# Casts kept out of the turning of the convolution's rows, and expert chunks gathered in thirds

## The edit

1. A cast of a chunk (gate, up, down) can now be issued in thirds. In layer 0's projections one whole chunk behind the last modulation load becomes six thirds, one behind each of the first six loads. The cast in the convolution stage of both layers is gone. The two casts behind the convolution now wait until all of `mixd` has landed. In the dense mixer one chunk less stands at the head, and blocks 1 to 4 issue three and then two thirds in place of three. The 48 chunks stay.
2. The scratch tensor becomes three (gate, up, down), with rows of 8 KB in place of 24 KB. Each chunk is fetched in three gathers with a semaphore each: gate behind the gate product, up behind the up product, down behind the down product. TensorE waits for each third ahead of the product that reads it. The first expert's preloads are cut in three as well.
3. Of the 16 stores into `mixd`, groups 12 to 15 move from SyncE's queue to ScalarE's; the loads of the rotary tables behind them wait for the last `og`.
4. Some 20 semaphores become entries of one counter for each engine that signals them (`pe_step`, `act_step`, `dve_step`); what is waited for stays the same.

```diff
@@ pe_program, expert stage
-            pe.wait_ge(S["wb%d" % c], t)
+            pe.wait_ge(S["wg%d" % c], t)
             if jn >= 2:
                 pe.wait_ge(S["ma"], jn - 2)
...
             x.then_inc(*S["mg"].tick(jn))
+            pe.wait_ge(S["wu%d" % c], t)
...
             o0 = 16 * ncg * 128
+            pe.wait_ge(S["wd%d" % c], t)
             pe.wait_ge(S["ma"], jn - 1)
@@ act_program, convolution
+        ac.wait_ge(S["fs"], l, 1, 1)
+        for g in range(12, CG):
+            a = g % 8 * 16
+            ac.wait_ge(S["cm"], l, g)
+            nc.scalar.dma_start(out=K.mixd[a:a + 16, 1, :, 0:nw], in_=K.og[g][:, 0:nw]).then_inc(*S["mxa"].tick(l, g % 8, by=16))
         for kc in range(2):
-            ac.wait_ge(S["mxd%d" % kc], l, 7)
+            ac.wait_ge(S["mxd%d" % kc], l, 3 if kc else 7)
+            if kc:
+                ac.wait_ge(S["mxa"], l, 7)
@@ pool_program
-    def cast(n):
+    def cast_part(n):
 
         for _ in range(n):
-            q = K.ncast
+            q, i = K.ncast // 3, K.ncast % 3
...
+            r0 = (e * 5 + c) * 128 if c < 5 else e * 128
+            row = (K.wex_d if c < 5 else K.wel_d)[i][r0:r0 + 128, :]
+            sig = S["cast%d" % (e > 0)]
+            if i < 2:
+                p.dma_start(out=row[:, 0:8 * nf].rearrange("p (k f) -> p k f", k=8),
+                            in_=(K.mg_d, K.mu_d)[i][0, e][:, f0:f0 + nf].rearrange("(k p) f -> p k f", p=128)).then_inc(*sig.tick(q, i, by=16))
+            else:
+                p.dma_start(out=row[:, 0:ncg * 1024].rearrange("p (i d) -> p i d", i=ncg),
+                            in_=K.md_d[0, e][f0:f0 + nf, :].rearrange("(i p) d -> p i d", p=128)).then_inc(*sig.tick(q, i, by=16))
+
+    def cast(n):
+        cast_part(3 * n)
...
                 ada_load(0, k + 1, K.adab2, 16, 48, "ada2", (0, k + 1))
-                if k == 6:
-                    cast(1)
+                if k < 6:
+                    cast_part(1)
...
-        po.wait_ge(S["cv"], l, 6)
-        cast(1)
         po.wait_ge(S["cm"], l, 7)
...
+        po.wait_ge(S["mxd0"], l, 7)
+        po.wait_ge(S["mxd1"], l, 3)
+        po.wait_ge(S["mxa"], l, 7)
         cast(2)
...
             if jb == 0:
                 cast(2)
-                po.wait_ge(S["fd"], 16)
-                cast(1)
             else:
...
-                        if k == 0:
-                            cast(1)
+                        cast_part(3 if k == 0 else 2)
...
-    def gather(t, c):
+    def gather(t, c, i):
         if t >= NT:
             return
+        sig = S["%s%d" % (("wg", "wu", "wd")[i], c)]
         if t:
-            po.wait_ge(S["wb%d" % c], t - 1)
+            po.wait_ge(sig, t - 1)
         else:
-            po.wait_ge(S["wp%d" % c])
...
+            po.wait_ge(S["wp%d" % c], 2)
+        n, top = (4096, lim) if c < 5 else (2048, liml)
+        rows = K.wix[:, t, c:c + 1] if c < 5 else K.wil[:, t:t + 1]
+        p.indirect_dma_start(K.wb[c][:, i * n:(i + 1) * n], None, (K.wex_d if c < 5 else K.wel_d)[i][:, :], IOA(ap=rows, axis=0), bounds_check=top, oob_is_err=False).then_inc(*sig.tick(t, by=16))
...
-    for jn in range(NT * NCH):
-        t, c = jn // NCH, jn % NCH
+    for jn in range(NT * NCH + 1):
+        if jn < NT * NCH:
+            po.wait_ge(S["mg"], jn)
+            gather(jn // NCH + 1, jn % NCH, 0)
+            po.wait_ge(S["mu"], jn)
+            gather(jn // NCH + 1, jn % NCH, 1)
+        if jn == 0:
+            continue
+        t, c = (jn - 1) // NCH, (jn - 1) % NCH
         po.wait_ge(S["md"], t, c)
-        gather(t + 1, c)
+        gather(t + 1, c, 2)
@@ sp_program
-        for g in range(CG):
+        for g in range(12):
             kc, a = g // 8, g % 8 * 16
             sp.wait_ge(S["cm"], l, g)
             d(out=K.mixd[a:a + 16, kc, :, 0:nw], in_=K.og[g][:, 0:nw]).then_inc(*S["mxd%d" % kc].tick(l, g % 8, by=16))
+        sp.wait_ge(S["cm"], l, CG - 1)
...
     def preload(c):
-        if c < 5:
-            d(out=K.wb[c][:, 0:12288], in_=K.wsc_d[c * 128:(c + 1) * 128, :]).then_inc(*S["wp%d" % c].tick(by=16))
-        else:
-            d(out=K.wb[c][:, 0:6144], in_=K.wsl_d[0:128, :]).then_inc(*S["wp%d" % c].tick(by=16))
+        r0, n = (c * 128, 4096) if c < 5 else (0, 2048)
+        for i in range(3):
+            w = (K.wex_d if c < 5 else K.wel_d)[i]
+            d(out=K.wb[c][:, i * n:(i + 1) * n], in_=w[r0:r0 + 128, :]).then_inc(*S["wp%d" % c].tick(i, by=16))
```

More of the change, by code:

```diff
@@ L517, in key_turn @@
                     pe.wait_ge(S["dve_step"], "pb", l)
-                mm(ps[0:96, 6, 0:n], permv, sqr[0:96, 2, 0:n], True, True).then_inc(*S["krp"].tick(l, si))
+                mm(ps[0:96, 6, 0:n], permv, sqr[0:96, 2, 0:n], True, True).then_inc(*S["pe_step"].tick("krp", l, si))
             def key_sum():
@@ L524, in key_sum @@
                     x = mm(ps[:, 6, q:q + 1], sqk[:, q * 128:(q + 1) * 128], ones(96, 1), q == 0, q == n // 128 - 1)
-                x.then_inc(*S["krn"].tick(l, si))
+                x.then_inc(*S["pe_step"].tick("krn", l, si))
             def kv_sum():
@@ L596, in conv_sum @@
         def conv_sum(g):
-            pe.wait_ge(S["cyb"], l, g)
+            pe.wait_ge(S["act_step"], "cyb", l, g)
             mm(ps[:, 6, 0:nw], K.bm[:, :], K.ybf[:, g % 4, 0:nw], g == 0, g == CG - 1)
@@ L609, in pe_program @@
             if tc >= 4:
-                pe.wait_ge(S["aba"], l, tc - 4)
+                pe.wait_ge(S["act_step"], "aba", l, tc - 4)
             for kc in range(2):
@@ L618, in pe_program @@
                     x = mm(o, K.uT[:, kc, SEQ + (tc - 8) * 128:SEQ + (tc - 7) * 128], ccsc, True, True)
-            x.then_inc(*S["ab"].tick(l, tc))
+            x.then_inc(*S["pe_step"].tick("ab", l, tc))
         AB, a1k = K.AB, K.a1k
@@ L627, in pe_program @@
             if g == 1:
-                pe.wait_ge(S["aba"], l, ntc - 1)
+                pe.wait_ge(S["act_step"], "aba", l, ntc - 1)
             if g >= 5:
-                pe.wait_ge(S["cyv"], l, g - 5)
+                pe.wait_ge(S["dve_step"], "cyv", l, g - 5)
             pe.wait_ge(S["wt"], l, g)
@@ L648, in pe_program @@
                         x = mm(ps[:, 5, 2 + c:3 + c], AB[:, 4 + sc, c * 256 + 128:c * 256 + 256], altcol, sc == 0, sc == 3)
-                x.then_inc(*S["fq"].tick(l))
+                x.then_inc(*S["pe_step"].tick("fq", l))
         conv_sum(CG - 2)
         conv_sum(CG - 1)
-        pe.wait_ge(S["cyv"], l, CG - 1)
+        pe.wait_ge(S["dve_step"], "cyv", l, CG - 1)
         FB = ((1, 2), (3, 4), (6, 7), (0, 5))
@@ L686, in pe_program @@
                     x = mm(ps[:, bk, 0:256], AB[:, 8 + sc, c * 256 + 128:c * 256 + 256], K.d256[:, sc, 256:512], False, sc == 1)
-                x.then_inc(*S["fx"].tick(l, c))
+                x.then_inc(*S["pe_step"].tick("fx", l, c))
         pe.wait_ge(S["w_out"], l)
-        pe.wait_ge(S["cna"], l, 1)
-        pe.wait_ge(S["cnd"], l)
+        pe.wait_ge(S["act_step"], "cna", l, 1)
+        pe.wait_ge(S["dve_step"], "cnd", l)
         pe.wait_ge(S["fm2"], l, 1, 1)
@@ L695, in pe_program @@
         if not last:
-            pe.wait_ge(S["fxm"], l, 1)
+            pe.wait_ge(S["act_step"], "fxm", l, 1)
         N = prep_count(l)
@@ L860, in router @@
             x = nc.tensor.transpose(ps[:, RBK[st % 3], q4 * 128:(q4 + 1) * 128], K.xT[:, dc, tt * 128:(tt + 1) * 128], identf[:, :])
-        x.then_inc(*S["rtp"].tick(st))
+        x.then_inc(*S["pe_step"].tick("rtp", st))
         for q4 in range(4):
@@ L908, in prep_h @@
                 x = mm(ps[:, 4 + 2 * (t % 2) + half, q * 128:(q + 1) * 128], K.hld[t % 2][:, 0, dc * 128:(dc + 1) * 128], identb, True, True)
-            x.then_inc(*S["hp"].tick(t, half))
+            x.then_inc(*S["pe_step"].tick("hp", t, half))
     prep_h(0)
@@ L1134, in act_program @@
             else:
-                ac.wait_ge(S["krn"], l, si - 1)
+                ac.wait_ge(S["pe_step"], "krn", l, si - 1)
             ac.wait_ge(S["pd"], l, i)
@@ L1151, in act_program @@
             ac.wait_ge(S["dve_step"], "krr", l, si)
-            ac.wait_ge(S["krp"], l, si)
+            ac.wait_ge(S["pe_step"], "krp", l, si)
             square(7, sqr[:, 2, 0:n])
@@ L1165, in act_program @@
                 norm(l, "m", si + 2, 3)
-            ac.wait_ge(S["krf"], l, si)
+            ac.wait_ge(S["dve_step"], "krf", l, si)
             if si > 0:
@@ L1199, in act_program @@
         for tc in range(ntc):
-            ac.wait_ge(S["ab"], l, tc)
-            copy(K.AB[:, tc, :], ps[:, 1 + tc % 4, :], sc_x if tc < 8 else 1.0).then_inc(*S["aba"].tick(l, tc))
+            ac.wait_ge(S["pe_step"], "ab", l, tc)
+            copy(K.AB[:, tc, :], ps[:, 1 + tc % 4, :], sc_x if tc < 8 else 1.0).then_inc(*S["act_step"].tick("aba", l, tc))
         for g in range(CG):
@@ L1220, in act_program @@
         for g in range(CG):
-            ac.wait_ge(S["cdd"], l, g // 4)
+            ac.wait_ge(S["dve_step"], "cdd", l, g // 4)
```

(51 more changed lines are left out.)

12 lines of the change are left out of this document (5 added, 7 removed).

## The program it belongs to

```python
for l in range(DEPTH):
    sx, sc = modulation(c, ada_w[l], ada_b[l]), modulation(c_ctx, ada_w[l], ada_b[l])
    cols = adaln(x, mix_norm_g[l], sx[0], sx[1]) @ w_in[l]      # q, kv, conv and fourier columns
    attn = attend(q(cols), k(cols), v(cols))                    # 8 heads, 2048 x 2304
    conv = silu(layernorm(depthwise(a * sigmoid(g), conv_w[l])))# 256 channels, width 31
    four = real(fft2(cols[fourier]))                            # over positions and 64 channels
    x = x + sx[2] * (concat([attn, conv, four]) @ w_out[l])
    x = x + sx[5] * mixer(adaln(x, ffn_norm_g[l], sx[3], sx[4]))
# layer 0: (silu(h @ wg) * (h @ wu)) @ wd, DFF = 2816; its context tokens as well
# layer 1: top-2 of 8 experts of that form, weighted by the softmax of the two logits
```

## Baseline

| | |
|---|---|
| time, median of 3 runs | 3270.3 us (3268.12 to 3283.18) |
| profiled execution | 3289.76 us |
| its span, slowest core (7) | 3288.7 us |
| spans of the eight cores | 3198.5 to 3288.7 us |
| granted clock of the cores | 0.941 to 0.957 |
| PE / PEld busy | 2847.5 us (87%) / 1934.8 us (59%) |
| DVE / ACT / POOL busy | 1245.7 (38%) / 1249.4 (38%) / 532.1 us (16%) |
| cast DMA, 1024 KB each, gate / up / down | 31.2 / 38.6 / 46.8 us to landing |
| chain of waits | PE 63%, ACT 13%, DMA 10%, issue 7%, DVE 5% |

### One profiled run, no edit

One profiled execution on the slowest core, in us unless ns is written; L12 is line 12 of the kernel. 1 busy time (PEld: TensorE's weight loads), 2 busy tenths in 40 slices (PEclk: granted clock), 3 DMA queues, 4 the chain that ended last, 5 costly groups with the idle time before them and its releaser, 6 DMA issues.

```text
span 3288.7 us, 73030 instructions; the slowest of 8 cores (3198.5 to 3288.7 us)
## 1 busy us (share of the span) xinstructions
PE 2847.5 (87%) x29269; PEld 1934.8 (59%) x29269; DVE 1245.7 (38%) x2495; ACT 1249.4 (38%) x1782; POOL 532.1 (16%) x547
## 2 busy tenths in 40 slices
PE   4877888889979998976887893989898899999998
PEld 2443555544535544443555572878787787788787
DVE  1557655245424435766454152212121122122122
ACT  2545789984101112555898861111111111111111
POOL 0001000101000001001010035222222222222221
PEclk8988989999989999988998995999999999999999
DMA  9379999999976559979999976454544716624411
GB/s 205 79 125 137 102 109 100 110 123 129 139 127 128 105 97 110 124 123 131 113 112 110 107 175 270 122 166 106 159 119 143 232 31 235 231 38 149 114 31 21
DMA packets 242331, 418.08 MB, mean 127 GB/s; under 512 B 47120, under 2 KB 182032, under 8 KB 233616
## 3 DMA queue, kind: packets, MB, share of 16 engines
q0 software_dynamic: 199536, 343.87, 64.0%
q1 hardware_dynamic: 40160, 68.41, 6.6%
q10 hardware_dynamic: 2304, 1.12, 0.1%
HBM read 1107.30 MB, written 187.20 MB: 394 GB/s over the span
## 4 chain that ended last, share of the span: by engine, by line
PE 63%; ACT 13%; DMA 10%; issue 7%; DVE 5%; SPq 1%; POOL 1%; another core or an unknown queue 1%; ACTq 0%; DVEq 0%; POOLq 0%
PE psall L330 62%; ACT pt L960 10%; DMA wb_s<-wsc,wix 7%; DMA xin<-x 1%; POOL hs L2111 1%; DMA xp<-yd 1%; DVE xT L1360 1%; SPq L2196 1%; PE psall L860 1%; DVE ot L1352 1%; DMA qrow<-qrow 0%; SPq L2180 0%; DMA wb_s<-wsc 0%; ACT L960 0%
## 5 line engine op out<-in xcount | busy, mean ns | idle before, releaser
L330 PE MATMUL psall<-hTt,wb_s 128*128 128x128 bf16 x13728 | 826.8, 222 | 57.2 <-DMA wb_s<-wsc,wix 56.2
L330 PEld LDWEIGHTS psall<-hTt,wb_s 128*128 128x128 bf16 x13728 | 805.2, 99 | 108.5 <-issue 68.1
L960 ACT ACTIVATE pt<-psall,rk 128x1024 bf16<-128x1024 f32 (+1 forms) x592 | 603.1, 1098 | 71.0 <-PE psall L330 68.9
L1352 DVE TENSOR_TENSOR aT<-sg,psall 128x512 bf16<-128x512 f32 x234 | 150.5, 643 | 929.8 <-PE psall L330 929.2
L960 ACT ACTIVATE sg<-psall 128x512 f32<-128x512 f32 x234 | 131.7, 563 | 934.0 <-PE psall L330 932.8
L330 PE MATMUL psall<-qp,kp 96*128 96x512 bf16 x1168 | 364.4, 393 | 72.8 <-ACT pt L960 63.8
L330 PE MATMUL psall<-wb_s,aT 128*128 128x512 bf16 x1716 | 408.4, 379 | 0.0
L2123 POOL DMA_INDIRECT wb_s<-wsc,wix x195 | 194.5, 997 | 769.3 <-PE psall L330 714.2
L330 PEld LDWEIGHTS psall<-va,pt 128*128 128x128 bf16 x4640 | 222.2, 100 | 147.2 <-issue 63.4
L330 PE MATMUL psall<-va,pt 128*128 128x65 bf16 x4640 | 251.3, 196 | 43.2 <-issue 28.0
L1360 DVE SCALAR_TENSOR_TENSOR xT<-psall,mod,xT 128x512 f32<-128x512 f32 x320 | 235.4, 749 | 51.4 <-PE psall L330 34.1
(11 more groups left out here) (282 smaller groups left out, 3097.1 us busy)
## 6 DMA issues: line engine op xcount, KB each, us to landing
wsc<-moe_w_gate POOLq DMA_DIRECT2D x40, 1024.0 KB, 31.2
wsc<-moe_w_up POOLq DMA_DIRECT2D x40, 1024.0 KB, 38.6
wsc<-moe_w_down POOLq DMA_DIRECT2D x40, 1024.0 KB, 46.8
wb_s<-wsc SPq DMA_DIRECT2D x5, 3072.0 KB, 18.0
adab<-ada_w POOLq DMA_DIRECT2D x8, 1536.0 KB, 11.8
hs<-zt SPq DMA_DIRECT2D x13, 780.0 KB, 6.1
hld_s<-hs SPq DMA_DIRECT2D x39, 260.0 KB, 3.3
adab<-ada_w POOLq DMA_DIRECT2D x8, 1024.0 KB, 8.2
```

The lines of the kernel that those rows point to most:

```text
L330: return nc.tensor.matmul(o, lhsT=w, rhs=x, start=start, stop=stop)
L960: return nc.scalar.activation(out=o, in_=x, func=f, scale=scale, bias=bias)
L1352: return v.tensor_tensor(out=o, in0=a, in1=b, op=op)
```

## On the chip

Change in run time: +1.4%.

The changed kernel took 1.0145 times the time of the kernel before, 95% interval [1.0097, 1.0194]: it is slower, by about 47 us of 3270. Its ratio rests on two executions, of 3317.5 and 3332.2 us; with most kernels here, the one before included, some executions have half of the chip at a visibly lower TensorE clock, and the ratios leave them out.

A forecast was written before the change was run, and what follows sets the result against it. TensorE's waits were taken to bound two places: for expert weights at expert changes, and for turned rows in the convolution stages. 45 + 18 - 3 = 60 us saved, so 3210 us, between 3178 and 3252.

The forecast's parts named there:

- the 3 us: Layer 0's modulation loads and GpSimd: six cast thirds between the loads and three times as many gathers cost 3 us together.
- The way named as the strongest to the other side: Casts delay modulation loads TensorE waits for, smaller gathers sharing DMA engines land no earlier: about 3290 us; slower given 0.05.
- Expert weights, 45 of 60 us back: Expert stage: gate part asked for 7 to 8 us earlier, products wait for their own third; 45 of 60 us saved.
- the 56.2 us of core 7: Expert stage: TensorE stands 56.2 us for expert weights, in 23 waits; the estimate was 60 us in all.
- Convolution stages, 18 us: Both convolution stages: four of sixteen stores on ScalarE's queue and no cast running save 18 us.
- 4 us of issue and 5 us of landing in a layer: Convolution stage stores: 4 us of issue and 5 us of landing saved in each layer.
- Casts moved, part of the 3 us: Layer 0: six cast thirds between the modulation loads cost time, within 3 us put down jointly with the extra gathers.

## Afterwards

### Why the prediction was wrong

The prediction was 3210 us, faster by 60 us; the kernel became slower by 1.45%. The prediction expected 45 us from the expert stage and 18 us from the convolution stages, and took off 3 us for what the change adds.

**Main cause: the step that failed is the 3 us for "the gathers on GpSimd are three times as many".** Those 3 us were put down for the gathers and the moved casts together, with no row behind them. In fact the additional gathers stop TensorE on part of the chip. On cores 4 to 7 the expert stage grew from 1217.5 to 1317.9 us, while on cores 0 to 3 it shrank from 1203.2 to 1176.1 us; on core 7 TensorE stood 194 times, 102.8 us in all, nearly all inside groups of matmuls that wait for nothing, where it had no such stops before. With the old fetch of one gather for a chunk and the old scratch tensor, and all else of the change kept, the kernel took 0.9872 [0.9818, 0.9926] of the time before, with no gap between the halves. Two more empty gathers for a job, put into the kernel before with its own fetch untouched, brought the stops (299 of them, 163.0 us on core 7) and 3554.5 us at the median, beside 3269.6 us at the least without them; two plain DMAs of 128 rows at the same places brought none and a ratio of 1.0038. So the cause is indirect DMAs at this rate: not bytes, not small packets (two plain DMAs for a job on SyncE's queue made 112,784 of them, more than the changed kernel's 103,952, and took 1.0041 times the time before), not rows out of bounds (with rows in bounds core 1 still had 220 stops, 159.1 us), and not the number of rows (with 16 rows for each gather core 1 had 310 stops, 191.2 us, and with 128 rows 314 and 197.4 us). How a gather does it stays open.

**The way named as the strongest to the other side** gave 3290 us by late modulation loads and by thirds that land no earlier. The loads did land later, in layer 0's projections in 14.1 in place of 10.5 us (median on core 7), but TensorE stood only 2.5 us for one of them, and the wait for a modulation load that core 7 had before in the dense mixer (22.4 us) was gone. The thirds did land earlier, as the waits for weights show. The time lay on that side for another reason.

**Expert weights, 45 of 60 us back.** The mechanism was right: a chunk that is asked for in thirds, each behind its own product, is there sooner. On the undisturbed cores 0 to 3 the waits for expert weights fell from 37.1 to 10.5 us in the mean, a share near the forecast 45 of 60. The size was too large: the stage became 27 us shorter there. The forecast took the 56.2 us of core 7 for the chip, and only cores 6 and 7 had that much, the others 34.4 to 41.2 us. Beside the kernel with all of the change but the split fetch the gain on cores 0 to 3 is 43 us, which looks like the forecast 45. That is luck: only 31 us of it lie in the stage (1176.1 against 1207.6 us), and the other 12 us are a lead that is there before the experts' first gather.

**Convolution stages, 18 us.** Right in kind, and on core 7 in size. There the time from the convolution's first matmul to the output projection's went from 53.1 to 44.9 us in layer 0 and from 53.8 to 43.7 us in layer 1, 18.4 us together; in the mean of the cores it is 15.8 us. The two parts of the forecast, 4 us of issue and 5 us of landing in a layer, were not met singly: the issues of the 16 stores became 6.0 and 9.9 us shorter, and the median landing 2.2 and 4.1 us. The Trainium skill, page "DMA: Bandwidth & Descriptors", section "Issuing engines are not separate DMA queues", says that a second issuing engine saves only the sequencer's issue time, as all DMAs run on the same 16 engines. The trace does not speak against it: the issues became shorter, and in layer 0 the slowest store still took 8.2 us to land. The fall of the median landing (8.3 to 6.1 us and 10.9 to 6.8 us) goes with the cast that no longer runs there; it was not tried apart.

**Casts moved, part of the 3 us.** They were to cost something, and they gave. The last turned rows ahead of the convolution in layer 0 took 17.06 us to land on core 7 and take 7.44 us now, and the modulation wait of 22.4 us in the dense mixer is gone. So the change without the split fetch saved about 42 us, where the forecast had at most 18 us for that part.

**What stays open.** Why a gather stops TensorE and delays its signals, and why it hits one half or one pair of cores and spares the others, the runs don't show. The Trainium skill, page "DMA: Bandwidth & Descriptors", section "SWDGE vs HWDGE vs iDMA", says that a core inside GpSimd computes the descriptors of the DMAs issued from GpSimd, direct and indirect, and appends them to rings in SBUF. By that alone the plain DMAs on GpSimd's queue should disturb too; with 128 rows each they gave 1.0038, so the writing of the rings does not suffice as the reason. A gather also keeps GpSimd busy for longer, 1.00 us against 0.57 us for such a plain DMA, and no run had plain DMAs that keep it busy as long. The reading of the indices from SBUF was not tried by itself. The stops may also need the profile's own recording to be on; that was not tried either.

### What to carry to other kernels

Before a fetch is cut into more gathers, count the indirect DMAs for each microsecond of TensorE work, those that move nothing included: 3 for a job of 5.3 us were too many here, and 2 were at times, and an engine that is idle can still cost its neighbour time. Read a result core by core: the slowest core said "slower", the other half of the chip said that the idea works. Stops inside a group of matmuls without a semaphore are looked for by their distance to what the other engines issue, and a dummy instruction of the same kind in the old kernel tests the suspicion within one run.

### What the runs showed of the hardware

- Indirect DMAs on GpSimd's queue stop TensorE inside a group of matmuls, by 0.5 us in the mean (102.8 us in 194 stops), at the full granted clock and with DMA engines 20% busy; 350 matmuls in 30 us were done in place of 414. Plain DMAs at the same rate on the same queue did not.
- On the cores that are hit TensorE's signals are late too: ScalarE's activation began 1.31 to 1.68 us (medians) after the last matmul of the gate product did on cores 4 to 7, and 0.37 us on the others.
- The effect is there or not there for a part of the chip: cores 4 to 7 at 3291.5 to 3316.4 us beside cores 0 to 3 at 3146.7 to 3179.6 us, and with two gathers for a chunk in only some of the executions, once on cores 0 and 1 with cores 4 to 7 untouched. With two more gathers for a job in the kernel before, cores 0 to 3 were hit in all ten executions on one chip, and cores 4 to 7 in all five on another.
- It does not depend on the rows of a gather: 310 stops on core 1 with 16 rows and 314 with 128, and 220 with 128 rows in bounds.
